# Four of six modulation vectors moved from TensorE to VectorE in a hybrid encoder block

### What does this kernel compute?

```python
c_act = jax.nn.silu(c)
mod = (c_act @ w_ada[l] + b_ada[l])[:, None, :]             # (B, 1, 6D)
sh1, sc1, g1, sh2, sc2, g2 = jnp.split(mod, N_MOD, axis=-1)
h = rmsnorm(x, norm1_g[l]) * (1.0 + sc1) + sh1
proj = h @ w_in[l]                                           # [pool | q | k | v | g]
...                                                          # pooling mixer, retention
x = x + g1 * mixed
h2 = rmsnorm(x, norm2_g[l]) * (1.0 + sc2) + sh2
ffn = (jax.nn.silu(h2 @ w_gate[l]) * (h2 @ w_up[l])) @ w_down[l]
x = x + g2 * ffn
return rmsnorm(x, final_g)
```

### What does the change do?

sh2, sc2, g1 (48 jobs in the heads) and g2 (16 in the FFN) are now computed with output columns on the partitions. The weight rows for them are laid out by column on the host, 2048 inputs along the free axis. `c` is broadcast to all partitions by DMA and put through Silu, once before the shift of sh1 and once in the FFN. A job of `mod_lane` is two multiplications with accumulation of 1024 elements each on VectorE and one short sum with the bias. In the heads three slots hold loads of half the former size, and a step is one half; the pacing factor is doubled. In the FFN a step does one whole column block (two halves).

```diff
+    c_bc = ar.at(o_X + 12288, (D,), BF16)
+    B_cbc = Buf("cbc", o_X + 12288, 4096)
...
+    def mod_lane(v, col, get, then=None):
+        i = mlc[0] % 2
+        mlc[0] += 1
+        flat, bs = get()
+        for half in range(2):
+            sl = slice(half * 1024, half * 1024 + 1024)
+            sc.op("dve", lambda e, sl=sl, half=half: e.scalar_tensor_tensor(out=flat[:, sl], in0=flat[:, sl], scalar=1.0, in1=c_bc[:, sl],
+                                                                 op0=ALU.mult, op1=ALU.mult, accum_out=macc[:, i, half:half + 1]),
+                  reads=[B_cbc], writes=[bs, B_macc[i]])
+            if half == 0:
+                yield
+        sc.op("dve", lambda e: e.scalar_tensor_tensor(out=modT[:, v, col:col + 1], in0=macc[:, i, 0:1], scalar=macc[:, i, 1:2],
+                                                     in1=bT[:, v, col:col + 1], op0=ALU.add, op1=ALU.add),
+              reads=[B_bT, B_macc[i]], writes=[B_modT[v]])
+        if then is not None:
+            then()
...
-    ada_order = [(v, cb) for v in (0, 3, 4, 2) for cb in range(8)]
+    ada_order = [(0, cb) for cb in range(8)]
...
+    lane_order = [(v, col) for v in (3, 4, 2) for col in range(KC)]
+    lane_slots = [(ar.at(o_, (2048,), BF16), Buf(f"ln{i}", o_, 4096), sc.dsem(f"dln{i}")) for i, o_ in enumerate((o_W[2], o_W[2] + 4096, o_X + 8192))]
+    ring_lane = Ring(lane_slots)
...
+            lane_loaded.append(ring_lane.load(w_ada[v * 8 + col // 2][:, (col % 2) * 2048:(col % 2) * 2048 + 2048], n=2048))
     mod_jobs = [mod_slab(ring_ada, v, cb, 3, ada_loaded, ada_load) for v, cb in ada_order]
+    mod_jobs += [mod_lane(v, col, lambda: lane_loaded.pop(0), lane_load) for v, col in lane_order]
...
-            if (mstate[0] * 2 + mstate[1] - 16) * 108 < (rounds[0] - 1) * 48:
+            if (mstate[0] * 2 + mstate[1] - 16) * 108 < (rounds[0] - 1) * 96:
                 mod_step()
...
     while mstate[0] < 8:
         mod_step()
+    c_in = ar.at(o_KV0 + 8192, (D,), F32)
+    B_cin = Buf("cin", o_KV0 + 8192, 8192)
+    sc.dma("sp", sc.dsem("dcin"), c_in, crow.partition_broadcast(128), writes=[B_cin])
+    sc.op("act", lambda e: e.activation(out=c_bc, in_=c_in, func=AF.Silu), reads=[B_cin], writes=[B_cbc])
+    for _ in range(3):
+        lane_load()
     for t in range(4):
         shift_tile(t)
...
-    gmods = [mod_slab(ring4, 5, cb, 0) for cb in range(8)]
+    def gmod(cb):
+        flat, bs = ring4.load(w_ada[40 + cb])
+        gens = [mod_lane(5, 2 * cb + t_, lambda t_=t_: (flat[:, t_ * 2048:t_ * 2048 + 2048], bs)) for t_ in range(2)]
+        for g in gens:
+            for _ in g:
+                pass
+            yield
+    gmods = [gmod(cb) for cb in range(8)]
...
+            sc.dma("sp", sc.dsem("dcin4"), c_in4, crow.partition_broadcast(128), writes=[B_cin4])
+        if q_ == 5:
+            sc.op("act", lambda e: e.activation(out=c_bc, in_=c_in4, func=AF.Silu), reads=[B_cin4], writes=[B_cbc4, B_cbc])
```

More of the change, by code:

```diff
@@ L218, in build_nc @@
     cT = din("cT", [128, KC])
+    crow = din("crow", [D])
     w_ada = din("w_ada", [48, 128, 4096])
@@ L278, in build_nc @@
     modT = ar.alloc((6, KC), F32)
+    macc = ar.alloc((2, 2), F32)
     stat = ar.alloc((64,), F32)
@@ L368, in mod_slab @@
               reads=[B_bT], writes=[pb, B_modT[v]])
+    c_bc = ar.at(o_X + 12288, (D,), BF16)
+    B_cbc = Buf("cbc", o_X + 12288, 4096)
+    B_macc = [Buf("macc0"), Buf("macc1")]
+    mlc = [0]
+    def mod_lane(v, col, get, then=None):
[14 more added lines that the diff above has]
+            then()
     def bcast_row(v, dst, dst_buf, banks):
@@ L936, in ada_load, with lane_load @@
             ada_loaded.append(ring_ada.load(w_ada[v * 8 + cb]))
+    lane_order = [(v, col) for v in (3, 4, 2) for col in range(KC)]
+    lane_slots = [(ar.at(o_, (2048,), BF16), Buf(f"ln{i}", o_, 4096), sc.dsem(f"dln{i}")) for i, o_ in enumerate((o_W[2], o_W[2] + 4096, o_X + 8192))]
+    ring_lane = Ring(lane_slots)
+    lane_loaded = []
+    lane_n = [0]
+    def lane_load():
+        if lane_n[0] < len(lane_order):
+            v, col = lane_order[lane_n[0]]
+            lane_n[0] += 1
+            lane_loaded.append(ring_lane.load(w_ada[v * 8 + col // 2][:, (col % 2) * 2048:(col % 2) * 2048 + 2048], n=2048))
     mod_jobs = [mod_slab(ring_ada, v, cb, 3, ada_loaded, ada_load) for v, cb in ada_order]
+    mod_jobs += [mod_lane(v, col, lambda: lane_loaded.pop(0), lane_load) for v, col in lane_order]
     mstate = [0, 0]
@@ L1299, in build_nc @@
     NJP = NFC // 2
-    gmods = [mod_slab(ring4, 5, cb, 0) for cb in range(8)]
+    c_in4 = ar.at(o_hT + 6 * 8192, (D,), F32)
+    B_cin4 = Buf("cin4", o_hT + 6 * 8192, 8192)
+    c_bc4, B_cbc4 = c_bc, Buf("cbc4", o_X + 12288, 4096)
+    gslab = []
+    def gmod(cb):
[6 more added lines that the diff above has]
+    gmods = [gmod(cb) for cb in range(8)]
     nextdown = [0]
@@ L1460 @@
     wd = f(w_down)[0].reshape(NFC, 128, 4, 512).transpose(2, 1, 0, 3)
+    wa = f(w_ada)[0]
+    lanes = wa[:, 4096:].reshape(D, 32, 2, 128).transpose(1, 3, 2, 0).reshape(32, 128, 4096)
     shared = {
-        "w_ada": tiles(f(w_ada)[0], 256), "b_ada": pp(f(b_ada)[0]),
+        "w_ada": np.concatenate([tiles(np.ascontiguousarray(wa[:, :4096]), 256), lanes], axis=0), "b_ada": pp(f(b_ada)[0]),
         "g1n": pp(f(norm1_g)[0]), "g2n": pp(f(norm2_g)[0]), "fg": f(final_g),
@@ L1479 @@
         m["cT"] = pp(c[b])
+        m["crow"] = c[b]
         in_maps.append(m)
```

### What did one profiled run look like?

The page is one execution under the profiler, slowest core; times in us unless marked ns, Lnnn a source line. Parts: engine busy times, 40 slices in busy tenths (PEclk is TensorE's granted clock), DMA queues, the critical chain, the costliest instruction groups (busy, mean ns, idle before and its releaser), DMA issues.

```text
span 3071.3 us, 39620 instructions; the slowest of 8 cores (3063.2 to 3071.3 us)
## 1 busy us (share of the span) xinstructions
PE 2907.2 (95%) x15184; PEld 1439.9 (47%) x15184; DVE 825.7 (27%) x1498; ACT 656.6 (21%) x1276; POOL 139.7 (5%) x251
## 2 busy tenths in 40 slices
PE   4668899999999999999999999999999999999997
PEld 3334556565655444444444444444444444444443
DVE  1353544444446554000000000000000011221212
ACT  2633235353435433000000000000010000000000
POOL 0001000000000000000000000000000000000010
PEclk8889999999999999999999999999999999999999
DMA  9566486646265579656353353453531484959582
GB/s 187 175 120 120 100 147 116 130 91 132 60 119 170 180 229 202 124 102 107 72 92 77 74 98 76 75 102 67 86 79 48 162 274 160 326 173 315 176 257 107
DMA packets 82346, 422.97 MB, mean 138 GB/s; under 512 B 10000, under 2 KB 18320, under 8 KB 40976
## 3 DMA queue, kind: packets, MB, share of 16 engines
q0 software_dynamic: 35792, 244.86, 39.6%
q1 hardware_dynamic: 46368, 175.58, 17.1%
HBM read 499.57 MB, written 96.47 MB: 194 GB/s over the span
## 4 chain that ended last, share of the span: by engine, by line
PE 82%; DVE 7%; DMA 3%; issue 3%; ACT 2%; another core or an unknown queue 2%; DVEq 0%; SPq 0%; ACTq 0%; POOL 0%; POOLq 0%
PE ps L1289 40%; PE ps L1395 19%; PE ps L629 11%; PE ps L1121 3%; PE ps L742 3%; PE ps L350 2%; PE ps L1406 1%; DMA arena<-x 1%; DMA arena<-cs 1%; DVE arena L1175 1%; DVE arena L661 1%; PE ps L866 1%; DMA arena<-wsc 1%; PE ps L801 1%
## 5 line engine op out<-in xcount | busy, mean ns | idle before, releaser
L1289 PE MATMUL ps<-arena 128*128 128x512 bf16 x5632 | 1218.8, 379 | 0.9 <-ACT arena L382 0.9
L1289 PEld LDWEIGHTS ps<-arena 128*128 128x128 bf16 x5632 | 549.6, 98 | 663.0 <-issue 2.9
L1395 PE MATMUL ps<-arena 128*128 128x512 bf16 x2640 | 570.0, 379 | 0.0
L629 PE MATMUL ps<-arena 128*128 128x512 bf16 x2048 | 477.8, 389 | 20.6 <-ACT arena L477 16.6
L1295 DVE TENSOR_TENSOR arena<-ps,arena 128x512 bf16<-128x512 f32 x176 | 121.7, 691 | 1111.2 <-PE ps L1289 1098.5
L1395 PEld LDWEIGHTS ps<-arena 128*128 128x128 bf16 x2640 | 258.3, 98 | 311.5
L1293 ACT ACTIVATE arena<-ps 128x512 f32<-128x512 f32 x176 | 105.1, 597 | 1074.7 <-PE ps L1289 1074.0
L629 PEld LDWEIGHTS ps<-arena 128*128 128x128 bf16 x2048 | 199.5, 100 | 252.4 <-issue 46.5
L1121 PE MATMUL ps<-arena 128*128 128x512 bf16 x1024 | 229.7, 381 | 0.8 <-DMA arena<-wsc 0.8
L1349 DVE TENSOR_TENSOR arena<-ps,arena 128x512 f32<-128x512 f32 x64 | 43.9, 686 | 416.6 <-PE ps L1395 401.8
L1353 ACT ACTIVATE arena<-arena 128x512 bf16<-128x512 f32 x64 | 40.3, 630 | 533.7 <-DVE arena L1351 531.5
(11 more groups left out here) (110 smaller groups left out, 1509.1 us busy)
## 6 DMA issues: line engine op xcount, KB each, us to landing
arena<-wsc POOLq DMA_DIRECT2D x83, 1024.0 KB, 6.8
arena<-w_ada POOLq DMA_DIRECT2D x48, 1024.0 KB, 11.9
arena<-x SPq DMA_DIRECT2D x32, 1024.0 KB, 10.2
arena<-w_gate POOLq DMA_DIRECT2D x22, 1024.0 KB, 11.2
arena<-w_up POOLq DMA_DIRECT2D x22, 1024.0 KB, 14.7
actd<-arena SPq DMA_DIRECT2D x88, 256.0 KB, 4.5
arena<-w_in POOLq DMA_DIRECT2D x20, 1024.0 KB, 16.4
wsc<-w_down POOLq DMA_DIRECT2D x20, 1024.0 KB, 21.3
```

The source lines that it names most:

```text
L629: ins = e.matmul(PS[bank][:, :], lhsT=slab[:, kc, fc * 128:(fc + 1) * 128], rhs=hT[:, kc, tt * 512:(tt + 1) * 512], start=(kc == 0), stop= ...
L1289: ins = e.matmul(PS[bank][:, :].rearrange("p (a b) -> p a b", b=128), lhsT=slab[:, kc, jj * 128:(jj + 1) * 128], rhs=h2T[tt][:, :, kc, :], ...
L1395: ins = e.matmul(PS[bo + m][:, :], lhsT=chv[:, a, m * 128:(m + 1) * 128], rhs=slab[:, a, :], start=(j == 0), stop=(j == NFC - 1))
```

### How fast was the old version?

| | |
|---|---|
| time, median of 3 (lowest, highest) | 3073.96 us (3073.89, 3074.12) |
| profiled execution, its own time | 3072.88 us |
| span in the profile, slowest core | 3071.3 us |
| TensorE (PE) busy | 2907.2 us, 95% |
| VectorE (DVE) busy | 825.7 us, 27% |
| ScalarE (ACT) busy | 656.6 us, 21% |
| row products of all 48 slabs (L350) on PE | 103.8 us |

### What happened to the run time?

Change in run time: -1.1%.

The changed kernel takes 3042.44 us (median of 4 executions) against 3074.04 us for the kernel before, a ratio of 0.9886 with a 95% interval of 0.9873 to 0.9900: about 35 us faster (the medians differ by 31.6 us). Its profiled execution took 3038.96 us, with spans of 3027.3 to 3037.4 us by core. Forecast were 3034 us and a range of 3004 to 3070. Some executions, one of the four here and many in the later runs, ran at a lower granted clock on some cores: the ratio above leaves that one out, the ratios of the later runs have wide intervals, and stage lengths are read only on cores whose mean granted clock was 0.976 or more.

The account below looks back on a forecast made before the run. The prediction took the kernel to be bound by TensorE in the retention heads and the FFN. From 3074 us it took off 80 us of TensorE work and gave back 40 us: 3034 us, range 3004 to 3070.

Parts of the forecast that it names:

- The price of the TensorE work: Heads and FFN: one modulation slab costs TensorE 1.91 us of row products and 0.60 us of turning; together 80 us.
- nearly all on the path: Heads and FFN: nearly all of the 80 us taken off TensorE was to shorten the kernel's time.
- The FFN part: FFN: eight slabs leave TensorE, 20 us with the turn; VectorE has room there, so its work is free.
- The estimate of one half: Heads, VectorE: one multiply-and-accumulate of 1024 elements was to take 1.29 us, the 96 of them 124 us in all.
- VectorE's share in the heads: Heads: VectorE's busy share was to rise from 0.5 to about 0.85, by estimate.
- The 40 us given back: Heads and before the shift: VectorE stalls 25 us, first head 10 and broadcast of c with Silu 5.
- 25 for the stalls: Heads: TensorE waiting on VectorE in the q rounds and in the second half of a k pair, put at 25 us.
- 10 more for the first head: First head, with its window sums and lane loads still in flight: 10 us lost.
- The stalls in q: q rounds of the heads: VectorE was to need about as long as TensorE; part of 25 us, no size alone.
- The stalls in k: Second half of a k pair: score mask late for the next output matmuls; part of 25 us, no size alone.
- The broadcast of c with its Silu: Before the shift: broadcasting c and applying Silu was to cost 5 us.
- The slower case: Heads: halves before state updates and masks show in full on TensorE, 124 us against 80 gained, 3118 us; chance of slower 0.13.

### Why was the prediction right, and where a term was off?

The main cause of the gain: TensorE lost work that lay on its path. With the 24 modulation slabs left out of the heads and nothing in their place, the heads took 565.7 us against 618.9, 53.2 us less; with g2 alone moved to VectorE the slowest span fell by 20.9 us, and in the changed kernel the FFN is 20.1 us shorter. The main cause of what was lost again: VectorE takes its instructions in order, and the 96 halves of 1.22 us stand among operations that TensorE waits for. With the halves in place the heads took 602.3 us, 36.6 more than with no modulation at all; cutting each half to 64 elements, with all loads and the order kept, brought the heads from 600.0 to 576.4 us on a core where they take 567.9 with no modulation.

**The price of the TensorE work was right, its place on the path not quite.** The forecast took 80 us off TensorE, 20 in the FFN and 60 in the heads, nearly all on the path. The FFN part, 8 slabs of 2.5 us, was right (20.1 and 20.9 measured). In the heads TensorE's busy time fell by 61.6 us when the modulation was left out, as priced, but their length by 53.2. The step that was off is "nearly all on the path": TensorE then waited 33.1 us for other engines where it had waited 24.9. Its waits for the window sums of the first head grew from 11.0 to 15.7 us, those of the output products from nothing to 6.4, those for VectorE's state updates from 8.8 to 11.0, and smaller waits of 5.1 us went. In the q stage of head 1, where TensorE had been busy 39.28 of 39.80 us, its busy time fell by 3.7 us and the stage by 2.6.

**The estimate of one half held.** 1.29 us is 745 ns at 512 elements and 1.06 ns for each further one. That rate does not come out of the two durations named with it (284 ns at 128 elements and 745 at 512, different operations, give 1.20 ns); the two-tensor operations of the kernel before, 284 ns at 128 and 692 ns at 512 elements, give 1.06. A half measured 1.215 us and 0.08 us for reading its accumulator. VectorE's share in the heads was put at 0.85; the forecast's own 124 us on top of a half make 0.70 of 619 us, and 0.68 was measured over the heads, 0.86 in the q stage of head 1.

**The 40 us given back were right in sum, by luck in part.** On core 1 36.6 us were lost in the heads, and the first k came 3.7 us later: 40.3; on the six cores that can be compared it is 32 to 42 us. The forecast had 25 for the stalls, 10 more for the first head and 5 for the Silu, and gave no sum for any of them. On core 1 the first head lost 12.9 us against the run without modulation and the other three 23.7; on core 2 they lost 7.5 and 24.6. The k stages of the other three lost 4.3, 6.5 and 3.7, the q stages of heads 1 and 2 lost 5.6 and 6.3, and the g stages nothing.

**The stalls in q came as forecast.** VectorE was to need about as long as TensorE there. A q stage with about 8 halves loses as much as a k stage with 14, and VectorE was already busy for 26 of 40 us there before the change. With no half in the q rounds, these stages fell from 42.8 and 43.8 us to 37.2, and without any modulation they take 37.2 and 37.5.

**The stalls in k came by another way.** The score mask was to come late for the output products. No wait of TensorE in the heads ended with the mask; the output products stood 10.5 us for ScalarE's scaling, and the scaling 15.2 us for the reciprocal on VectorE (8.8 before). The k stages of heads 1 to 3 took 75.4 to 76.3 us, one of them 78.0, with 11 to 16 halves in them and with the half before or behind the retention work, 71.4 to 71.8 with none, and 72.2 to 72.9 with short halves: the loss there goes with the duration of a half, and neither with their number nor with these two places.

**The broadcast of c with its Silu** was put at 5 us and cost 3.2 at the spot on core 1: a table load of 1.28 us and 1.91 us of Silu on ScalarE stand before the shift, and TensorE's wait for the shift grew from 3.95 to 7.18 us. Over the cores the first k came 3.7 to 8.4 us later.

**The slower case** had every half exposed in full, 124 us. It did not come: 36.6 us over 96 halves are 0.38 us of the 1.3 for each. In the FFN, with 32 halves, TensorE was busy 1240.4 of 1241.3 us.

**Amount or place.** With the halves behind the retention work of their round and not in front, the heads took 589.7 us on a core where they had taken 600.0: that place is worth about 10 us. It does not part amount from place, for the new place held up the reciprocal instead (ScalarE's wait for it grew from 15.3 to 48.1 us). On that core 32.1 us were lost in the heads. 23.6 of them go with the duration of the halves; the other 8.5, which stay when each half multiplies 64 elements only, are left open between the fixed cost of the short operations, their place and the loads.

So on core 1 53.2 + 20.1 gained less 36.6 + 3.7 lost gives 33.0 us by these runs; its span fell by 34.0 us, and the measured medians by 31.6.

### What carries over to other kernels?

Work taken off the bound engine is worth its duration only in stages where that engine has nothing else to wait for (here 62 us of work were worth 53); leave the work out without a substitute once, and the gross gain is known. Work given to a second engine is free where that engine's results are not awaited soon (here the FFN) and dear where it stands in order in front of operations that the first engine needs (here the q rounds), so choose its rounds by that engine's load stage by stage, not by its average. When it is moved out of one stage, look at what its later end holds up: with no halves in the q rounds the heads gained 17 us, and 13 of them went again before the FFN.

### What did the runs show of the hardware?

A multiply with accumulation of two bf16 operands on VectorE took 219 ns at 64 elements and 1217 ns at 1024, so 998 / 960 = 1.04 ns for each element, about the 1.06 ns of the two-tensor operations with f32 input in the kernel before (284 ns at 128 elements, 692 ns at 512); 16-bit operands brought no speed here. The table of the Trainium skill, page "VectorE: DVE Perf Modes", section "The perf-mode tier table (the rule you actually need)", gives a plain `tensor_tensor` in bf16 twice the rate and does not list this operation; by the measurement it gets none of that.

Reading the accumulator shows as an instruction of its own, 82 ns, and the one-column sum took 220 ns.

A long wait of TensorE costs more than the wait. After standing 10.10 us for the window sums, the next projection group took 5.46 us instead of 3.62 (timeline of TensorE, kernel after, core 1):

```profile
334.77 1.86 PE L710 MATMUL ps<-arena 128*128 128x512 bf16 x4 [10.10 <-DVE arena L697]
336.43 5.46 PE L655 MATMUL ps<-arena 128*128 128x512 bf16 x16
341.72 1.03 PE L710 MATMUL ps<-arena 128*128 128x512 bf16 x4
```

The stretches of the same spot (columns as in the heads) show TensorE's clock beside it; the granted clock is the number ahead of the last two:

```profile
334.00:336.00 2.00, 1.23 (x3) 0.43 (x4) 1.68 (x5) 0.07 (x1) 0.00 (x0) 0.50 0.00 0
336.00:338.00 2.00, 2.00 (x6) 0.73 (x5) 1.48 (x4) 1.31 (x2) 0.20 (x1) 0.50 0.00 0
338.00:340.00 2.00, 2.00 (x6) 0.73 (x5) 0.00 (x0) 0.00 (x0) 0.33 (x1) 0.50 0.63 98
340.00:342.00 2.00, 2.00 (x11) 0.85 (x9) 0.01 (x1) 0.00 (x0) 0.00 (x0) 0.96 0.96 177
```

In the 10 us up to 334, with TensorE busy for 0.67 us, it is 0.80 on average; after the wait it is 0.50 (1.2 GHz) until 340 us and 0.96 in the next 2 us. The operation after the wait took 0.83 us more than its like at 341.72 and the group 1.84 more than 3.62, so this wait cost 2.7 us beside its 10.10. The mean granted clock of the first k stage is 0.86 after the change and 0.92 before, where the two waits for window sums were 11.0 us in all and not 20.4.
